# Dividing 272 keys into tiles of 96, 96 and 80 in place of 128, 128 and 16

**Profile.** The page is one execution under the profiler, slowest core; times in us unless marked ns, Lnnn a source line. Parts: engine busy times, 40 slices in busy tenths (PEclk is TensorE's granted clock), DMA queues, the critical chain, the costliest instruction groups (busy, mean ns, idle before and its releaser), DMA issues.

```text
span 1856.6 us, 29729 instructions
## 1 busy us (share of the span) xinstructions
PE 1825.4 (98%) x12488; PEld 1685.6 (91%) x12488; DVE 1017.0 (55%) x1339; ACT 812.7 (44%) x1134; POOL 156.6 (8%) x165
## 2 busy tenths in 40 slices
PE   9999999999898999999999999999999999999997
PEld 8999767888898799999999889999999999999995
DVE  5545655455644455455555555565565665565556
ACT  5334455444543444444444444443443344344343
POOL 1004364000000014000000000000000000000000
PEclk9999999999899999999999999999999999999998
DMA  9554433355488544555555556555555555555552
GB/s 304 169 172 137 137 114 114 127 190 193 144 191 270 165 132 140 153 182 182 182 182 182 182 183 209 197 183 181 182 190 187 185 181 182 190 193 181 181 182 90
DMA packets 178009, 325.80 MB, mean 175 GB/s; under 512 B 5856, under 2 KB 36080, under 8 KB 177648
## 3 DMA queue, kind: packets, MB, share of 16 engines
q1 hardware_dynamic: 173584, 318.08, 52.4%
q10 hardware_dynamic: 4336, 6.44, 1.9%
HBM read 319.25 MB, written 5.24 MB: 175 GB/s over the span
## 4 chain that ended last, share of the span: by engine, by line
issue 63%; PE 27%; POOL 4%; DMA 3%; ACT 1%; DVE 1%; POOLq 0%; SPq 0%; DVEq 0%
PE acc L463 4%; PE acc L465 4%; PE acc L464 4%; PE acc L479 2%; PE acc L480 2%; PE acc L481 2%; DMA rel_scratch<-reltab 2%; PE acc L494 2%; PE acc L495 2%; PE acc L493 2%; DMA bias<-rel_scratch 1%; POOL ybuf L1847 1%; PE scores L572 1%; PE aux L606 1%; POOL tmp L1825 1%
## 5 line engine op out<-in xcount | busy, mean ns | idle before, releaser
L1329 DVE TENSOR_TENSOR wlo<-raw,whi 128x1024 fp32r<-128x1024 f32 x592 | 739.3, 1250 | 703.4 <-ACT whi L969 702.3
L969 ACT ACTIVATE whi<-raw 128x1024 fp32r<-128x1024 f32 x592 | 625.3, 1058 | 779.8 <-PE acc L481 486.4
L479 PE MATMUL acc<-hhi,whi 128*128 128x256 f32 x2304 | 658.4, 286 | 6.5 <-DVE wlo L1329 5.6
L480 PE MATMUL acc<-hlo,whi 128*128 128x256 f32 x2304 | 654.4, 284 | 0.0
L481 PE MATMUL acc<-hhi,wlo 128*128 128x256 f32 x2304 | 654.3, 284 | 0.0
L479 PEld LDWEIGHTS acc<-hhi,whi 128*128 128x128 f32 x2304 | 444.4, 193 | 11.4 <-issue 6.5
L480 PEld LDWEIGHTS acc<-hlo,whi 128*128 128x128 f32 x2304 | 444.6, 193 | 0.4
L481 PEld LDWEIGHTS acc<-hhi,wlo 128*128 128x128 f32 x2304 | 444.5, 193 | 0.0
L463 PE MATMUL acc<-whi,fhi 128*128 128x512 f32 x352 | 137.1, 389 | 0.0
L464 PE MATMUL acc<-wlo,fhi 128*128 128x512 f32 x352 | 137.1, 389 | 0.0
L465 PE MATMUL acc<-whi,flo 128*128 128x512 f32 x352 | 136.9, 389 | 0.0
(11 more groups left out here) (249 smaller groups left out, 2225.5 us busy)
## 6 DMA issues: line engine op xcount, KB each, us to landing
raw<-w_in SPq DMA_DIRECT2D x116, 1024.0 KB, 5.4
raw<-w_gate_up SPq DMA_DIRECT2D x88, 1024.0 KB, 5.0
raw<-w_down SPq DMA_DIRECT2D x44, 1024.0 KB, 5.0
raw<-w_out SPq DMA_DIRECT2D x32, 1024.0 KB, 5.0
raw<-w_branch_a SPq DMA_DIRECT2D x8, 1024.0 KB, 5.1
raw<-w_branch_b SPq DMA_DIRECT2D x8, 1024.0 KB, 5.0
rel_scratch<-reltab ACTq DMA_DIRECT2D x1, 3072.0 KB, 34.3
xres<-x SPq DMA_DIRECT2D x4, 512.0 KB, 9.7
```

The costliest lines, as they stand in the source:

```text
L479: nc.tensor.matmul(o, hi, hi_of[:, kt, 0:TOK], start=kt == 0 and c % 2 == 0, stop=False)
L480: nc.tensor.matmul(o, hi, lo_of[:, kt, 0:TOK], start=False, stop=False)
L969: nc.scalar.activation(whi[:, j % 4], raw[:, j // 2, 2 * (j % 2):2 * (j % 2) + 2, :], ACT.Copy).then_inc(hi_ready, 1)
L1329: nc.vector.tensor_tensor(wlo[:, j % 4], raw[:, j // 2, 2 * (j % 2):2 * (j % 2) + 2, :], whi[:, j % 4].bitcast(F32), ALU.subtract).then_in ...
```

**Timings so far.**

| | before |
|---|---|
| median of 3 runs | 1860.51 us (1858.67 to 1861.13) |
| span of the profiled execution | 1856.6 us |
| TensorE matmul (PE) busy | 1825.4 us, 98% |
| TensorE weight load (PEld) busy | 1685.6 us, 91% |
| VectorE (DVE) busy | 1017.0 us, 55% |
| ScalarE (ACT) busy | 812.7 us, 44% |
| GpSimd (POOL) busy | 156.6 us, 8% |
| DMA | 175 GB/s over the span |

**Reference program.**

```
h = concat(meta, x)                                   # 16 + 256 rows
qa, ka, va, ga, qb, kb, vb, gb = split(rmsnorm(h) @ w_in)
A:  p = softmax(qa @ ka.T / sqrt(128))                # 272 keys
    ya = (p @ va) * silu(ga)
B:  a = softmax(q1 @ k1.T / 8 + bias) - lam * softmax(q2 @ k2.T / 8 + bias)
    yb = rmsnorm(a @ vb) * silu(gb)
h = h + rmsnorm(concat(ya, yb) @ w_out)               # then the second block
```

**Patch.** The keys of the first block are divided as 0 to 95, 96 to 191 and 192 to 271. The transposes of the probabilities, ScalarE's copies of them, the products with the values, and the transposes and copies that make the value tiles all follow that division. The numbers of transposes, products and copies stay what they were; the two separate tiles for the 16 meta rows go. The keys' half of block `kva` (KVA, 0) is left as it was.

```diff
+KEY_TILES = ((0, 96), (96, 96), (192, 80))
...
-        vb = place("vb", [P, TT, 1024], at=o_1 + 16896)
-        vbm = place("vbm", [META, 1024], at=o_1 + 25088)
+        vb = place("vb", [P, 3, 1024], at=o_1 + 16896)
...
-        va = place("va", [P, TT, 256], at=o_1 + 39552)
-        vam = place("vam", [META, 256], at=o_1 + 41600)
+        va = place("va", [P, 3, 256], at=o_1 + 39552)
...
+                if (b, half) != (KVA, 0):
+                    for at, tiles in ((0, KEY_TILES[0:2]), (1, KEY_TILES[2:3])):
+                        if at:
+                            bank = aux_bank()
+                        for i, (k0, rows) in enumerate(tiles):
+                            for c in range(2):
+                                done = nc.tensor.transpose(bank[0:rows, i * 256 + c * P:i * 256 + (c + 1) * P], src[:, c, k0:k0 + rows], ident)
+                        done.then_inc(aux_ready, 1)
+                        aux_used((("rows", "last rows")[at], n), (rows_taken, n + 1))
+                    return
...
-                        for k in range(2):
-                            nc.tensor.transpose(bank[:, k * P:(k + 1) * P], p[:, k * P:(k + 1) * P], ident)
-                        nc.tensor.transpose(bank[0:META, TOK:TOK + P], p[:, TOK:KEYS], ident).then_inc(aux_ready, 1)
+                        for k, (k0, rows) in enumerate(KEY_TILES):
+                            done = nc.tensor.transpose(bank[0:rows, k * P:(k + 1) * P], p[:, k0:k0 + rows], ident)
+                        done.then_inc(aux_ready, 1)
...
-                    v, vm = (vb, vbm) if is_b(n) else (va, vam)
+                    v = vb if is_b(n) else va
...
-                        for k in range(2):
-                            nc.tensor.matmul(o, w[:, k * P:(k + 1) * P], v[:, k, c], start=k == 0, stop=False)
-                        done = nc.tensor.matmul(o, w[0:META, TOK:TOK + P], vm[0:META, c], start=False, stop=True)
+                        for k, (_, rows) in enumerate(KEY_TILES):
+                            done = nc.tensor.matmul(o, w[0:rows, k * P:(k + 1) * P], v[0:rows, k, c], start=k == 0, stop=k == 2)
...
-                            nc.scalar.activation(pt[:, i, 0:TOK], bank[:, 0:TOK], ACT.Copy)
-                            done = nc.scalar.activation(pt[0:META, i, TOK:TOK + P], bank[0:META, TOK:TOK + P], ACT.Copy)
+                            nc.scalar.activation(pt[0:96, i, 0:2 * P], bank[0:96, 0:2 * P], ACT.Copy)
+                            done = nc.scalar.activation(pt[0:80, i, 2 * P:3 * P], bank[0:80, 2 * P:3 * P], ACT.Copy)
...
+                if (b, half) != (KVA, 0):
+                    act.wait_ge(aux_ready, use["rows", n])
+                    nc.scalar.activation(dst[0:96, 0:2, :], aux[(use["rows", n] - 1) % 2][0:96, :].rearrange("p (i c) -> p i c", c=256), ACT.Copy)
+                    act.wait_ge(aux_ready, use["last rows", n])
+                    nc.scalar.activation(dst[0:80, 2, :], aux[(use["last rows", n] - 1) % 2][0:80, 0:256], ACT.Copy).then_inc(rows_taken, 1)
+                    return
```

More of the change, by code:

```diff
@@ L1023, in _ @@
             act.wait_ge(meta_in, 16)
-            nc.scalar.activation(vb[0:META].rearrange("p a b -> p (a b)"), metax[:], ACT.Square, accum_out=ss[0:META, 2:3]).then_inc(squares1, 1)
+            nc.scalar.activation(vb[0:META, 0:2, :].rearrange("p a b -> p (a b)"), metax[:], ACT.Square, accum_out=ss[0:META, 2:3]).then_inc(squares1, 1)
             act.wait_ge(start_in, 16)
@@ L1059, in take_rows @@
                     at = part * CW + half * 256
-                    dst, dst_meta = vb[:, :, at:at + 256], vbm[:, at:at + 256]
+                    dst = vb[:, :, at:at + 256]
                 elif half == 0:
@@ L1063, in take_rows @@
                 else:
-                    dst, dst_meta = va[:], vam[:]
+                    dst = va[:]
+                if (b, half) != (KVA, 0):
[4 more added lines that the diff above has]
+                    return
                 act.wait_ge(aux_ready, use["rows", n])
```

**Forecast.** The prediction took TensorE to bound the first block's attention. Savings of 5.5 us (A items), 4.6 (B items) and 2.4 (projection products) sum to 12.5, less about 1 lost to the GpSimd wait: 1849 us, range 1845.5 to 1859.

**Outcome.** Run time went down by 0.62%.

| | before | after |
|---|---|---|
| median | 1860.49 us (1858.67 to 1861.13, 4 runs) | 1848.31 us (1847.85 to 1849.47, 4 runs) |
| ratio to before | | 0.9938, 95% interval 0.9926 to 0.9951 |
| span of the profiled execution | 1856.6 us | 1846.2 us |
| TensorE matmul busy | 1825.4 us | 1811.1 us |
| first score product starts | 146.7 us | 147.7 us |

The change saves 12.2 us, 9.1 to 13.8 by the interval. The profiled executions differ by 10.4 us in their spans; but the one of after reached its first score product 1.0 us later. That delay is there before 20 us, ahead of the first work that the change touches (transposes for the value tiles, 109.6 us), and goes along with the clock: the granted clock of the first 20 us was 1.00 before and 0.91 after. From the first score product to the end the changed kernel takes 1846.2 - 147.7 = 1698.5 us, against 1856.6 - 146.7 = 1709.9: 11.4 us less.

The account below looks back on a forecast made before the run.

Parts of the forecast that it names:

- TensorE sets the time there, and only its stream counts: First block's attention: TensorE busy throughout except one 3.7 us wait for GpSimd; ScalarE's copies and the transposes keep their number.
- A change of row count exposes a weight load: Products with the values: switching between 128 and 16 rows leaves the load unhidden, first 16-row product 0.21 us after the fourth.
- 96 and 80 rows are handled as 128: Products with the values: these heights were expected to have hidden loads, at 0.11 us per instruction.
- An A item's products save 0.69 us, a B item's 0.29, and the projection product behind each item another 0.1: Twelve products per A item, six per B: eight A save 5.5 us, sixteen B 4.6, projection products 2.4.
- About 1 us only lengthens the wait for GpSimd: Items just ahead of TensorE's wait for GpSimd: about 1 us of the 12.5 us saved only lengthens that wait.
- The strongest way to the other side, five breaks in an A item where there were four: A items: 96 and 80 rows each change handling, eight times 0.2 us more, ending at 1862 us; chance of slower 0.05.

**Why the prediction was right, and which of its terms were mis-sized.**

The prediction was 1849 us and the kernel took 1848.31. The main cause of the gain is that the products with the values no longer change between 128 and 16 contraction rows in TensorE's stream. This is shown by a kernel that kept the old division of 128, 128 and 16 keys and only padded the 16-row products with zeros to 128 rows: it took 1848.15 us. From its first score product to the product behind its last A item it took 212.47 us, where the changed kernel took 212.45 and the kernel before 222.99. With tiles of 104, 104 and 64 keys the time was 1858.77 us, no gain over the 1859.40 of the kernel before, timed along with it.

The number came out closer than its terms. The prediction put 12.5 us as saved at the items and about 1 us as lost again, 11.5 us in all. In the traces 12.2 us are saved at the items and 1.7 lost again, so that 10.5 arrive. The spans of the two profiled executions differ by 10.4 us, the medians by 12.2 (9.1 to 13.8); that this equals the items' 12.2 is chance, and it is not fine enough to tell 10.5 from 11.5. That the time came within 1 us of the prediction is in part luck.

**TensorE sets the time there, and only its stream counts: right in the main.** Its one large wait was for GpSimd, 3.7 us before and 4.1 after; the others from 160 to 372 us came to 1.2 us before and 1.6 after. The transposes gained nothing: six of an A item took 0.57 us before and 0.58 after.

**A change of row count exposes a weight load: right.** Before, a 16-row product started 0.21 us behind the one ahead of it, and its load started with it and not before. After, twelve products of an A item start 0.11 us apart. Putting the two 16-row products of an A item side by side, with all else as before, cut an item from 2.01 to 1.62 us by leaving out two of the four changes: about 0.2 us a change. Of the four 16-row instructions that then stood in a row, the last two started 0.11 us apart, as those of 128 rows do. The Trainium skill says, in "TensorEngine Tiling (Array Packing)", section "Key Properties", that changing the tiling mode, and not merely the tile, drains TensorE. The trace agrees in that products of 128, 96 and 80 rows run together without breaks and that a change to or from 16 rows costs about 0.2 us; what the array does inside that gap no record shows.

**96 and 80 rows are handled as 128: right.** The projection products around them have 128 rows, and neither border shows a break. With 64 rows in the third tile the A item took 2.01 us again.

**An A item's products save 0.69 us, a B item's 0.29, and the projection product behind each item another 0.1: right in sum, one step off in place.** The products went from 2.01 to 1.26 us and from 1.05 to 0.69, so they save 0.75 and 0.36 us. The unbroken step is the predicted 0.11 us. But the prediction also gave 0.11 us to the last step, up to the projection product, and that step fell from 0.20 to 0.03. The projection product's own step hardly changed: 0.33 us before and 0.32 after behind an A item, 0.23 and 0.20 behind a B item. A step of 0.31 us stands behind the transposes too, which change no row count. So the projection product does lose its exposed load (it started with the product at 369.73 us, and now starts at 360.13, 0.03 us ahead of it), but the gain lies in the step ahead of that product and not behind it. With both steps an A item saves 0.77 us where 0.79 was predicted, and a B item 0.38 to 0.39 where 0.39 was; 8 x 0.77 + 16 x 0.38 = 12.2 us.

**About 1 us only lengthens the wait for GpSimd: right in kind, too small.** At the first A item 4.5 us of the B items' 6.1 have arrived (159.08 us from the first score product before, 302.33 - 147.71 = 154.62 after); the A items bring 6.1 us, nearly all of theirs (from there to the product behind the last one it is 63.91 us before, 57.83 after). With the change in B items alone 4.4 us arrived there. So about 1.6 us of the B items' gain is lost. About 0.9 us is lost at the wait, which grew by 0.45 us. Behind it TensorE runs for a while at the lower of its two clock levels, 1.2 GHz, with products of 0.63 us in place of 0.39: before from 262.98 us, where the wait ended, until 265.99, and after from 260.74 until 264.46, 3.7 us in place of 3.0. Most of the rest, about 0.2 us each, goes in three places around score products, in two of which TensorE now waits for VectorE. That VectorE would be late there the prediction left out.

**The strongest way to the other side, five breaks in an A item where there were four: did not come.** It would have needed 96 and 80 rows to break the stream.

**What to carry to other kernels.**

Where TensorE is the bottleneck, look in its timeline for products whose number of contraction rows differs from their neighbours': if the load's record starts with the product and not before it, the step is exposed. Here each change between 16 rows and 128, or between 64 and 104, cost about 0.2 us. Divide a remainder evenly, pad it with zeros, or put the short products side by side; here the first two were worth the same. Check which heights run with full ones on the chip, since 80 rows did here and 64 did not. Count the step ahead of the next product as well as the one behind it, and compare them with those around other, unchanged work. Then ask what the earlier arrival runs into: here 1.7 us of 12.2 was lost again, mostly at waits for other engines.

**What the runs showed of the hardware that was not expected.**

A change in the number of columns of the stationary tile, 128 to 16 and back, breaks nothing: in the kernel that pads the 16-row products and clears the padding on VectorE, TensorE's timeline has transposes of 128 and of 16 stationary columns in turn.

```profile
361.24 0.38 PE L581 MATMUL aux<-start_c,pbuf 128*128 128x128 f32 x2
361.46 0.27 PE L582 MATMUL aux<-start_c,pbuf 128*16 128x128 f32 x1
361.57 0.38 PE L581 MATMUL aux<-start_c,pbuf 128*128 128x128 f32 x2
```

The two of 128 columns start at 361.24, the one of 16 at 361.46 and the next of 128 at 361.57, 0.11 us each, while a change between 128 and 16 rows costs about 0.2 us more.

In that kernel the clearing stood at the start, with ScalarE waiting for it, and it took 1853.41 us. TensorE's first projection product came 3.65 us later than in the kernel before, and the granted clock of the first 20 us was 0.86 of full speed and not 1.00. With the same clearing on GpSimd, waited for late, the kernel took 1848.15 us, and its first scores came at 146.3 us, against 146.7 before.

The granted clock differed between the kernels before and after in stretches where they do the same work. In the first 20 us it was 1.00 before and 0.91 after, and the first scores came 1.0 us later after; from 470 to 620 us it was 0.94 and 0.97, and 0.9 us was gained there. So a microsecond between two traces is read stretch by stretch.
